# Both feed-forward blocks by one level of Strassen's scheme, seven block products, with a part of the norm factor on GpSimd

## The chip, the cores and the metric

The kernel runs on one core of a Trainium2 chip. The metric is the device time of one launch in microseconds. A core has TensorE (PE, matmuls; PEld is its weight load), VectorE (DVE), ScalarE (ACT) and GpSimd (POOL), which share the on-chip memory SBUF; matmul results land in PSUM, which GpSimd does not touch in this kernel. SyncE (SP) issues the transfers from HBM.

## What is computed

One inference step of a two-layer trunk on 512 prompt and 8 sample columns (T = 520). Layer 0 mixes by causal pooling and differential attention, layer 1 by a gated DeltaNet. Each layer ends with the feed-forward block that the change is about:

```python
D_MODEL, DEPTH, D_FF = 1024, 2, 2816

def rms_norm(x, g):
    y = xf * lax.rsqrt(jnp.mean(xf * xf, -1, keepdims=True) + EPS)
    return (y * g)

def swiglu(h, w_gu, w_d):
    gu = h @ w_gu
    return (jax.nn.silu(gu[..., :D_FF]) * gu[..., D_FF:]) @ w_d

for layer in range(DEPTH):
    ...
    hp = hp + yp
    hp = hp + swiglu(rms_norm(hp, norm_ffn[layer]), w_gate_up[layer], w_down[layer])
    hs = hs + swiglu(rms_norm(hs, norm_ffn[layer]), w_gate_up[layer], w_down[layer])
y_prompt = rms_norm(hp, norm_final)
```

## The kernel before

Activations lie with features on the 128 partitions and the T = 520 tokens in columns, in two chunks of CH = 260. A float32 product is made of three float16 ones: high half of the weight by high half and by low half of the activation, and low half of the weight by the high half. Weights come from HBM in float32 to `stage` (two slots). ScalarE writes the high half to `wh` (times 64, `next_split`), VectorE the low half to `wl` (`split_lo`, L1209: stage times 64 less wh). TensorE waits for both (`hi_ready`, `lo_ready`) and runs `product` (L1780): for each k of 128 input rows three operand pairs by two chunks, all added in PSUM. A slot is split again when its matmuls are done.

The work is a list of phases (`PHASES`): in0, out0, gu0, dn0, in1, out1, gu1, dn1. gu is gate and up (22 units of 2048 columns a partition, 2 tiles of 128 hidden rows each, 8 k), dn is down (8 units of 2816 columns, 1 tile each, 22 k). The norm factor `rstd` is not needed to start: activations enter gu only weighted by the norm's gains (`zh`, `zl`), TensorE computes the mean square behind the first tile (`statistics`, L1824), and VectorE multiplies the results by rstd when it takes them out of PSUM (L1444).

In gu, two hidden tiles are gate unit and up unit. VectorE takes four results out, ScalarE makes the Silu (L995) and the high half `fh` (L999), GpSimd the product gate times up (L575) and the low half `fl` (L578). In dn, VectorE adds the results to the residual `hT` (L1424, L1753), ScalarE weights and squares it for the next norm (L809, L802), GpSimd adds the squares (L534). The last tile of dn1 is done chunk by chunk (L2388), so that the last norm of the first chunk runs early; L1760 and L1766 are VectorE's part of it.

Each engine executes its own instructions in the order in which they are written. They wait for each other by semaphores.

## Time and profile before

| what | value |
|---|---|
| median of 3 runs | 1306.17 us (1305.79 to 1306.8) |
| profiled execution, first to last instruction (span) | 1304.2 us |
| TensorE busy | 1285.2 us (99%) |
| VectorE busy | 640.4 us (49%) |
| ScalarE busy | 501.9 us (38%) |
| GpSimd busy | 374.7 us (29%) |
| feed-forward of layer 0, by the timeline | 205.4 to 560.3 us |
| feed-forward of layer 1, by the timeline | 938.9 to 1295.1 us |

The profile is one execution. Busy time of an engine is the time in which one of its instructions ran; a matmul's row lasts longer than the spacing of matmuls, since they are pipelined. Idle time before an instruction is put down to what released it. The granted clock is 1.00 where TensorE runs at full speed (2.4 GHz) and 0.50 at half (1.2 GHz).

### The profile page before, as it was taken

The page shows a single profiled execution, that of the slowest core. Times are in us where ns is not written, and L with a number is a line of the kernel's source. Part 1 is how long each engine was busy: PE and PEld are TensorE (multiplying, and loading weights), DVE is VectorE, ACT ScalarE, POOL GpSimd, SP SyncE. Part 2 cuts the span into 40 slices and gives each one's busy share as a digit, 9 for nine tenths or more (in the row PEclk, how much of TensorE's full clock was granted, in tenths as well). Part 3 has the DMA queues.
Part 4 walks back from the last instruction along what each step waited for, and adds up shares of the span by engine and source line. Part 5 has one row for each costly group of instructions (what it writes and reads, how often), then busy time and mean ns, then how long its engine had stood idle before and what let it go on. Part 6 is the DMA issues. An engine that isn't in the chain of part 4 may idle for free.

```text
span 1304.2 us, 27642 instructions
## 1 busy us (share of the span) xinstructions
PE 1285.2 (99%) x11347; PEld 1077.4 (83%) x11347; DVE 640.4 (49%) x1038; ACT 501.9 (38%) x809; POOL 374.7 (29%) x584
## 2 busy tenths in 40 slices
...
GB/s 263 221 168 289 167 98 97 98 159 96 96 96 109 133 90 89 74 88 34 73 58 98 75 88 82 50 98 91 105 97 96 99 94 102 91 124 130 90 45 66
DMA packets 32139, 140.88 MB, mean 108 GB/s; under 512 B 4633, under 2 KB 6937, under 8 KB 20154
## 3 DMA queue, kind: packets, MB, share of 16 engines
...
## 4 chain that ended last, share of the span: by engine, by line
PE 91%; DVE 5%; ACT 2%; issue 1%; POOL 0%; DMA 0%; SPq 0%; DVEq 0%; POOLq 0%
PE P L1780 64%; PE P L2138 10%; PE P L2327 2%; PE P L2313 1%; PE P L2388 1%; PE P L2147 1%; PE P L1858 1%; PE P L2321 1%; DVE wl L1524 1%; PE P L2357 1%; PE P L2153 1%; PE P L1990 1%; PE P L2368 1%; PE P L2339 1%; PE P L1933 1%
## 5 line engine op out<-in xcount | busy, mean ns | idle before, releaser
L1780 PE MATMUL P<-zh,wh 128*128 128x260 f16 x1712 | 329.3, 273 | 2.4 <-DVE wl L1229 2.4
L1780 PE MATMUL P<-zl,wh 128*128 128x260 f16 x1712 | 329.2, 273 | 0.0
L1780 PE MATMUL P<-zh,wl 128*128 128x260 f16 x1712 | 329.1, 273 | 0.0
L1209 DVE SCALAR_TENSOR_TENSOR wl<-stage,wh 128x2048 f16<-128x2048 f32 (+1 forms) x75 | 185.3, 2471 | 195.3 <-ACT wh L793 192.8
L1780 PE MATMUL P<-arena,wh 128*128 128x260 f16 x1816 | 276.2, 274 | 0.9 <-DVE hT L1424 0.3
L1780 PEld LDWEIGHTS P<-arena,wh 128*128 128x128 f16 x1816 | 175.7, 97 | 28.6 <-issue 1.2
L1780 PEld LDWEIGHTS P<-zh,wh 128*128 128x128 f16 x1712 | 164.3, 97 | 34.2 <-issue 8.1
L1780 PEld LDWEIGHTS P<-zh,wl 128*128 128x128 f16 x1712 | 165.7, 97 | 25.7
L1780 PEld LDWEIGHTS P<-zl,wh 128*128 128x128 f16 x1712 | 165.5, 97 | 25.7
L1780 PE MATMUL P<-arena,wl 128*128 128x260 f16 x908 | 174.6, 273 | 0.0
L793 ACT ACTIVATE wh<-stage 128x2048 f16<-128x2048 f32 (+1 forms) x80 | 161.8, 2023 | 3.6 <-PE P L1780 3.6
L575 POOL TENSOR_TENSOR arena<-arena 128x520 f32<-128x520 f32 x44 | 56.5, 1284 | 361.0 <-DVE arena L1444 361.0
L1444 DVE TENSOR_TENSOR arena<-P,rstd 128x520 f32<-128x520 f32 x88 | 61.2, 696 | 171.9 <-PE P L1780 168.8
L999 ACT ACTIVATE arena<-arena 128x520 f32 (+1 forms) x44 | 28.0, 637 | 198.8 <-POOL arena L575 198.8
L1780 PEld LDWEIGHTS P<-arena,wl 128*128 128x128 f16 x908 | 88.0, 97 | 13.5
L534 POOL TENSOR_TENSOR ssq<-ssq,sq 128x520 f32<-128x520 f32 x27 | 36.8, 1365 | 212.1 <-ACT sq L802 211.9
L2138 PE MATMUL P<-zh,wh 128*128 128x260 f16 x448 | 86.6, 275 | 0.0
L2138 PE MATMUL P<-zl,wh 128*128 128x260 f16 x448 | 86.2, 273 | 0.0
L2138 PE MATMUL P<-zh,wl 128*128 128x260 f16 x448 | 86.1, 273 | 0.0
L995 ACT ACTIVATE arena<-arena 128x520 f32<-128x520 f32 x44 | 28.0, 637 | 129.6 <-DVE arena L1444 129.6
L809 ACT ACTIVATE zh<-hT,par 128x520 f16<-128x520 f32 x24 | 17.4, 726 | 120.9 <-DVE hT L1424 109.2
L1489 DVE SCALAR_TENSOR_TENSOR arena<-arena 128x512 f32<-128x512 f32 x72 | 58.0, 806 | 1.3
...
## 6 DMA issues: line engine op xcount, KB each, us to landing
stage<-w_gu SPq DMA_DIRECT2D x44, 1024.0 KB, 4.9
stage<-w_in SPq DMA_DIRECT2D x23, 1024.0 KB, 5.0
...
stage<-w_out SPq DMA_DIRECT2D x8, 1024.0 KB, 5.4
...
arena<-delta_state SPq DMA_DIRECT2D x8, 512.0 KB, 3.7
o_ds<-arena SPq DMA_DIRECT2D x8, 512.0 KB, 6.9
```

Source lines behind the costliest of these rows:

```text
L534: ins = nc.gpsimd.tensor_tensor(ssq[:, :], ssq[:, :], sq[:, k % 2, :], ADD)
L575: nc.gpsimd.tensor_tensor(gu[:, j, :], gt[:, j, :], ut[:, j, :], MUL).then_inc(prod_done, 1)
L793: nc.scalar.activation(wh[:, j, 0:words], stage[:, j, 0:words], ACT.Copy, scale=WS).then_inc(hi_ready, 1)
L809: nc.scalar.activation(zh[:, k, :], hT[:, k, :], ACT.Copy, scale=par[:, NORM[b] + k:NORM[b] + k + 1]).then_inc(z_hi, 1)
L995: nc.scalar.activation(gt[:, j, :], gt[:, j, :], ACT.Silu).then_inc(silu_done, 1)
L999: nc.scalar.activation(fh[:, bass.ds(2 * i + j, 1), :], gu[:, j:j + 1, :], ACT.Copy).then_inc(f_hi, 1)
L1209: nc.vector.scalar_tensor_tensor(out=wl[:, j, 0:words], in0=stage[:, j, 0:words], scalar=WS, in1=wh[:, j, 0:words], op0=MUL, op1=SUB).then ...
L1444: nc.vector.tensor_tensor(paired(dst[:, j, :]), pm[j], paired(rstd[:, :]), MUL).then_inc(pm_free, 1)
L1489: ins = nc.vector.scalar_tensor_tensor(out=c, in0=x[:, i:i + SEQ], scalar=cw[:, i, a:a + 1], in1=c, op0=MUL, op1=ADD)
L1780: mm = nc.tensor.matmul(pm[j][:, c, :], w[:, wslot, o:o + 128], x[:, k, c * CH:(c + 1) * CH], start=(k == first and w is wh and x is xh), ...
L2138: mm = nc.tensor.matmul(pm[0][:, c, :], w[:, u % 2, o:o + 128], x[:, k, c * CH:(c + 1) * CH], start=(k == 0 and w is wh and x is zh), stop ...
L2327: mm = nc.tensor.matmul(v_out[:, 128 * m:128 * m + 128], dt2_x[:, 128 * m:128 * m + 128], nt_z[:, 128 * m:128 * m + 128], start=True, stop ...
```

## The change

Each feed-forward matrix product is computed by one level of Strassen's scheme in Winograd's form: the weight is cut in 2 x 2 blocks, input rows by output columns (B11, B12, B21, B22), the activation in halves of its rows and in the two token chunks, and seven products of blocks replace eight. Four sums of weight blocks are needed (T1 to T4), four sums of activation blocks, and the results are signed sums of the seven.

- **Units.** NU = 19 units a layer: 11 for gate/up (256 columns of each block, 4 k; B11, B12 are gate and up for the first half of the rows) and 8 for down (128 columns, 6 or 5 k). Each has seven products, in the order B11, T3, T2, B21, T1, T4, B22.
- **Weights.** SyncE loads four blocks a unit; GpSimd makes T1 to T4 (`weight_sum`, L736); ScalarE and VectorE split all seven (`convert`, L1711) into a ring of five slots of 1024 columns in wh and wl. A slot is refilled when the product five places earlier is done (or before the seam to in1, by `RING`).
- **Activation.** After each output tile ScalarE weights it, VectorE forms the sums of halves, and both halves are split (`half_operands`), in place of one weighting and one low half.
- **Results, gate/up.** Products add up in PSUM where signs allow. ScalarE copies three of them out (`f_cp`), VectorE subtracts from or scales others (`finals`, `f_fin`). VectorE applies rstd to the gate, and to the first token chunk of up; GpSimd applies it to the second chunk of up (L743), then multiplies gate by up and makes the three sums for the down operands (`gated`). ScalarE and VectorE split seven operand blocks a tile pair (`low_parts`).
- **Results, down.** VectorE adds every partial product to the residual with its sign (`leave_quarter`), seven times a unit, 260 columns each.
- **Around it.** Small inputs of layer 1 (wab, gates, cw, masks, the first states) are loaded in the down stage of layer 0 instead of gate/up, some buffers lie elsewhere, and the second block starts only when the outputs of layer 1's state have landed (`outs`, 16 * 7). The end runs the second chunk first.

Core of the diff:

```diff
+KINDS = ("B11", "T3", "T2", "B21", "T1", "T4", "B22")
+OPERAND = (0, 3, 5, 1, 4, 2, 6)
+RING = [m % 5 for m in range(NB7 - 7)] + [2, 3, 4, 2, 3, 4, 2]
...
+                sp.wait_ge(stat_ready, (2, 4)[layer])
+                ffn_load("B22", 1, layer)
...
+                if kind == "T3":
+                    pool.wait_ge(ld1[p], first_load(p, n, layer))
+                    pool.wait_ge(ld2[p], second_load(p, n, layer))
+                    if n >= 1:
+                        pool.wait_ge(c_lo, base + 7 * (n - 1) + 2)
...
+                    pool.wait_ge(c_lo, base + 7 * n + 3)
+                    a, b = source("T2", n), source("B21", n)
+                nc.gpsimd.tensor_tensor(source(kind, n), a, b, ADD).then_inc(t_sum, 1)
...
+            def gated(n, layer):
...
+                pool.wait_ge(f_fin, FINALS * layer + 9 * n + 9)
+                nc.gpsimd.tensor_tensor(later, later, rstd[:, CH:T].unsqueeze(1).to_broadcast([128, 2, CH]), MUL
+                                        ).then_inc(prod_done, 1)
...
+                nc.gpsimd.tensor_tensor(g, g, u, MUL).then_inc(prod_done, 1)
...
+                nc.gpsimd.tensor_tensor(quad(u)[:, 0:2, :], x[:, 0:2, :], x[:, 1:4:2, :], SUB).then_inc(prod_done, 1)
...
+                nc.gpsimd.tensor_tensor(u[:, 2 * CH:3 * CH], g[:, 0:CH], u[:, CH:2 * CH], SUB).then_inc(prod_done, 1)
...
+                nc.gpsimd.tensor_tensor(u[:, 3 * CH:4 * CH], g[:, 2 * CH:3 * CH], u[:, 2 * CH:3 * CH], SUB
...
+            def convert(m, layer):
...
+                dve.wait_ge(c_hi, NB7 * layer + m + 1)
+                nc.vector.scalar_tensor_tensor(out=ringl[:, o:o + w], in0=source(KINDS[i], n), scalar=WS,
+                                               in1=ringh[:, o:o + w], op0=MUL, op1=SUB).then_inc(c_lo, 1)
...
+                for n in range(NU):
+                    for i in range(7):
+                        if n < NG and i >= 3:
+                            finals(n, i)
+                        if n >= NG:
+                            leave_quarter(n, i)
+                        for m in NEXT[7 * n + i]:
+                            convert(m, layer)
+                        if 1 <= n <= NG and i in (3, 4):
+                            low_parts(n - 1, i == 4)
...
+                        pe.wait_ge(c_lo, NB7 * layer + m + 1)
...
+                        for t in range(2 if n < NG else 1):
+                            room(n, i, t)
...
+                                for w, x in ((ringh, xh), (ringh, xl), (ringl, xh)):
+                                    mm = nc.tensor.matmul(bank, w[:, o:o + 128], x[:, k, :],
...
-            phase("gu0", zh, zl, z_ready(1), lambda: statistics(1))
-            phase("dn0", fh, fl, f_ready(0))
+            ffn(0)
+            pe.wait_ge(dn_out, LEAVES)
```

What the two engines beside TensorE do for two hidden tiles, in their order. GpSimd before, one pass of its loop over gate/up (L575 gate times up, L578 low half):

```order
L575 TENSOR_TENSOR arena<-arena 128x520
L573 REGISTER_ALU
L574 REGISTER_ALU
L575 TENSOR_TENSOR arena<-arena 128x520
L578 ISA
L578 TENSOR_TENSOR arena<-arena 128x520
```

GpSimd in the changed kernel, one unit in the middle of gate/up (L743 rstd on a chunk of up, L747 gate times up, L750 to L754 operand sums, L736 sums of weight blocks):

```order
L743 TENSOR_TENSOR arena<-arena,rstd 128x2x260
L747 TENSOR_TENSOR arena<-arena 128x1040
L750 TENSOR_TENSOR arena<-arena 128x520
L752 TENSOR_TENSOR arena<-arena 128x260
L754 TENSOR_TENSOR arena<-arena 128x260
L736 TENSOR_TENSOR stage<-stage,arena 128x1024
L736 TENSOR_TENSOR arena<-stage,sq 128x1024
L736 TENSOR_TENSOR stage<-stage 128x1024
L736 TENSOR_TENSOR stage<-stage,arena 128x1024
```

Four operations of 520 columns (the second low half follows) have become nine, with 6696 columns against 2080.

VectorE before, one pass over the same two tiles (L1444 results out of PSUM with rstd, L1209 low half of a weight unit):

```order
L1444 TENSOR_TENSOR arena<-P,rstd 128x520
L1441 REGISTER_ALU
L1444 TENSOR_TENSOR arena<-P,rstd 128x520
L1208 REGISTER_ALU
L1209 SCALAR_TENSOR_TENSOR wl<-stage,wh 128x2048
```

VectorE in the changed kernel, products 3 to 6 of a unit (L1726, L1730, L1734, L1737 results out of PSUM, L1711 low half of a weight block, L1749 to L1753 low halves of operands, L1742 rstd on the gate):

```order
L1726 TENSOR_TENSOR arena<-P,arena 128x260 x2
L1711 SCALAR_TENSOR_TENSOR wl<-arena,wh 128x1024
L1749 SCALAR_TENSOR_TENSOR arena<-arena 128x260
L1751 TENSOR_TENSOR arena<-arena 128x2x260
L1730 TENSOR_TENSOR arena<-P,arena 128x260 x2
L1711 SCALAR_TENSOR_TENSOR wl<-stage,wh 128x1024
L1753 TENSOR_TENSOR arena<-arena 128x4x260
L1734 TENSOR_TENSOR arena<-P,arena 128x260 x2
L1742 TENSOR_TENSOR arena<-arena,rstd 128x1040
L1711 SCALAR_TENSOR_TENSOR wl<-arena,wh 128x1024
L1737 TENSOR_TENSOR arena<-P,rstd 128x260 x2
L1711 SCALAR_TENSOR_TENSOR wl<-stage,wh 128x1024 x2
```

The last row's second entry belongs to product 0 of the next unit. Products 0 to 2 carry one L1711 each and nothing else; the low halves of the operands (L1749 to L1753) and rstd on the gate lie with the results at products 3 to 5.

## Rows read from the trace of the kernel before

**Rows 1.** Page, part 1: busy us (share of the span) and instructions.
```profile
PE 1285.2 (99%) x11347; PEld 1077.4 (83%) x11347; DVE 640.4 (49%) x1038; ACT 501.9 (38%) x809; POOL 374.7 (29%) x584
```
**Rows 2.** Page, part 4: the chain that ended last, by engine and by line.
```profile
PE 91%; DVE 5%; ACT 2%; issue 1%; POOL 0%; DMA 0%; SPq 0%; DVEq 0%; POOLq 0%
PE P L1780 64%; PE P L2138 10%; PE P L2327 2%; PE P L2313 1%; PE P L2388 1%; PE P L2147 1%; PE P L1858 1%; PE P L2321 1%; DVE wl L1524 1%; PE P L2357 1%; PE P L2153 1%; PE P L1990 1%; PE P L2368 1%; PE P L2339 1%; PE P L1933 1%
```
**Rows 3.** Busy time by stretch, 50 us of gate/up in layer 1; clock, DMA share last.
```profile
core 0: us, PE busy (x) PEld busy (x) DVE busy (x) ACT busy (x) POOL busy (x), PEclk, DMA share, GB/s
1000.00:1050.00 50.00, 50.00 (x450) 43.31 (x448) 15.10 (x13) 13.52 (x15) 12.72 (x11) 1.00 0.30 105
```
**Rows 4.** Timeline of TensorE, start of gate/up in layer 0: start, duration, line.
```profile
205.38 0.38 PE L1780 MATMUL P<-zh,wh 128*128 128x260 f16 x2
...
210.74 1.04 PE L1824 MATMUL P<-ssq,onesD 128*128 128x260 f32 x4
211.61 0.39 PE L1780 MATMUL P<-zh,wh 128*128 128x260 f16 x2
```
**Rows 5.** Timeline of TensorE: end of block 0, both ends of block 1.
```profile
560.26 0.38 PE L1780 MATMUL P<-zh,wh 128*128 128x260 f16 x2
...
938.89 0.38 PE L1780 MATMUL P<-zh,wh 128*128 128x260 f16 x2
...
1294.86 0.27 PE L2388 MATMUL P<-arena,wl 128*128 128x260 f16 x1
```
**Rows 6.** GpSimd's groups by shape: count, busy us, mean ns of one.
```profile
L575 POOL TENSOR_TENSOR arena<-arena 128x520 f32<-128x520 f32 x44 | 56.5, 1284 | 361.0 <-DVE arena L1444 361.0
...
L731 POOL TENSOR_TENSOR arena<-arena 128x1024 f32<-128x1024 f32 x8 | 15.2, 1897 | 30.7 <-ACT arena L1077 30.7
...
L687 POOL TENSOR_TENSOR arena<-arena 128x16 f32<-128x16 f32 x16 | 3.4, 216 | 0.0
```
**Rows 7.** VectorE's groups by shape, the same columns.
```profile
L1209 DVE SCALAR_TENSOR_TENSOR wl<-stage,wh 128x2048 f16<-128x2048 f32 x59 | 135.9, 2303 | 144.2 <-ACT wh L793 141.7 <-ACT wh L832 2.4
...
L1229 DVE SCALAR_TENSOR_TENSOR wl<-stage,wh 128x512 f16<-128x512 f32 x4 | 2.7, 686 | 0.6 <-ACT wh L842 0.6
...
L1760 DVE SCALAR_TENSOR_TENSOR hT<-P,hT 128x260 f32<-128x260 f32 x2 | 0.9, 428 | 8.0 <-PE P L2388 8.0
```
**Rows 8.** ScalarE's groups by shape, the same columns.
```profile
L793 ACT ACTIVATE wh<-stage 128x2048 f16<-128x2048 f32 x64 | 121.3, 1895 | 3.6 <-PE P L1780 3.6
```
**Rows 9.** Timeline of VectorE, output phase of layer 1: start, duration, line.
```profile
919.50 0.76 DVE L1221 SCALAR_TENSOR_TENSOR zl<-hT,par,zh 128x520 f16<-128x520 f32 x1
...
924.14 2.56 DVE L1209 SCALAR_TENSOR_TENSOR wl<-stage,wh 128x2048 f16<-128x2048 f32 x1
926.62 3.48 DVE L1221 SCALAR_TENSOR_TENSOR zl<-hT,par,zh 128x520 f16<-128x520 f32 x2
```
**Rows 10.** Timeline of GpSimd at the same place, and one such addition alone.
```profile
192.28 1.29 POOL L534 TENSOR_TENSOR ssq<-ssq,sq 128x520 f32<-128x520 f32 x1 [4.73 <-ACT sq L802]
...
922.91 1.63 POOL L534 TENSOR_TENSOR ssq<-ssq,sq 128x520 f32<-128x520 f32 x1
925.39 4.15 POOL L534 TENSOR_TENSOR ssq<-ssq,sq 128x520 f32<-128x520 f32 x2 [0.85 <-ACT sq L802]
```
**Rows 11.** Timelines of GpSimd and VectorE, input phase of layer 1.
```profile
772.56 1.28 POOL L762 TENSOR_TENSOR arena<-arena 128x512 f32<-128x512 f32 x1
772.82 0.70 DVE L1471 TENSOR_TENSOR arena<-P,rstd 128x520 f32<-128x520 f32 x1 [0.18 <-PE P L2138]
...
782.75 1.05 POOL L642 TENSOR_TENSOR arena<-arena 128x520 f32<-128x520 f32 x1
783.33 1.03 DVE L1524 SCALAR_TENSOR_TENSOR wl<-stage,wh 128x512 f16<-128x512 f32 x1
783.75 0.66 POOL L624 COPY arena<-arena 128x8 f32<-128x8 f32 x1
```
**Rows 12.** Busy time by stretch, near start and end; the clock is third from last.
```profile
8.00:12.00 4.00, 2.84 (x24) 2.28 (x25) 3.57 (x6) 4.00 (x9) 0.00 (x0) 1.00 1.02 392
...
1298.00:1300.00 2.00, 0.00 (x0) 0.00 (x0) 2.00 (x7) 0.00 (x0) 0.00 (x0) 0.64 0.38 128
```
**Rows 13.** Page, part 6: transfers, KB each, median us from issue to landing.
```profile
stage<-w_gu SPq DMA_DIRECT2D x44, 1024.0 KB, 4.9
...
arena<-delta_state SPq DMA_DIRECT2D x8, 512.0 KB, 3.7
```

More of the change, by code:

```diff
@@ L39 @@
 OUT_ROWS = (3, 4, 2, 0, 1, 5, 6, 7)
+FFN_ROWS = (tuple(range(8)), OUT_ROWS)
 NPG = PAST // PAGE
@@ L60, with k_range, block_words, product_count @@
 UNITS = _u
+NG, NU = 11, 19
+KINDS = ("B11", "T3", "T2", "B21", "T1", "T4", "B22")
+OPERAND = (0, 3, 5, 1, 4, 2, 6)
+NB7 = 7 * NU
+RING = [m % 5 for m in range(NB7 - 7)] + [2, 3, 4, 2, 3, 4, 2]
+PREV = [max((i for i in range(m) if RING[i] == RING[m]), default=None) for m in range(NB7)]
+NEXT = {k: [m for m in range(NB7) if PREV[m] == k] for k in range(NB7)}
+PRODUCTS, FINALS, LEAVES, COPIES = 14 * NG + 7 * (NU - NG), 9 * NG, 7 * (NU - NG), 6 * NG
+SUMS = [("T3", 0), ("T1", 0), ("T2", 0), ("T3", 1), ("T1", 1), ("T4", 0)]
+for _n in range(NU):
+    SUMS += [(k, i) for k, i in (("T2", _n + 1), ("T3", _n + 2), ("T1", _n + 2), ("T4", _n + 1)) if i < NU]
+SUM_AT = {s: i + 1 for i, s in enumerate(SUMS)}
+def k_range(n):
+    return (0, 4) if n < NG else ((0, 6), (6, 11))[(n - NG) % 2]
+def block_words(n):
+    return 1024 if n < NG else 128 * (k_range(n)[1] - k_range(n)[0])
+def product_count(m):
+    n, i = divmod(m, 7)
+    return 14 * n + 2 * i + 2 if n < NG else 14 * NG + 7 * (n - NG) + i + 1
+def halves(rows):
+    events, come = [], []
+    for k in rows:
+        come.append(k)
+        new = [("A", k)] if k < 4 else []
+        p = k % 4
+        if p in come and p + 4 in come:
+            new.append(("B", p))
+        events.append(new)
+    return events
 LEVELS = 6
@@ new lines, in hybrid_trunk, with source @@
+        A3 = [arena[:, AS_AT + 1024 * i:AS_AT + 1024 * i + 1024] for i in range(3)]
+        Z4 = [arena[:, ZX_AT + 768 * i:ZX_AT + 768 * i + 768] for i in range(4)]
+        E2 = [stage[:, i, 2048:2816] for i in range(2)]
+        def source(kind, n):
+            p = n % 2
+            at = {"T1": "B12", "T4": "T2"}
+            kind = at[kind] if kind in at else kind
+            if n <= 12:
+                s = {"B11": S5[3 * p], "B12": S5[1 + 3 * p], "B22": (A3[0], sqf)[p], "B21": A3[1], "T3": A3[2],
+                     "T2": S5[2]}[kind]
+            else:
+                s = {"B11": Z4[p], "B12": Z4[2 + p], "B22": E2[p], "B21": A3[1], "T3": A3[2], "T2": A3[0]}[kind]
+            return s[:, 0:block_words(n)]
@@ L458, in _, with ffn_load @@
-            stream(w_gu[0], "gu0", skip=8)
-            stream(w_dn[0], "dn0")
-            for u in range(FIRST_UNIT["in1"], FIRST_UNIT["in1"] + 2):
-                weights(w_in1, u, u % 2, u - FIRST_UNIT["in1"], WORDS[u])
+            def ffn_load(kind, n, layer):
+                p = n % 2
+                i, j = int(kind[1]) - 1, int(kind[2]) - 1
+                dst = source(kind, n)
+                if n < NG:
+                    src = w_gu[layer][2 * n + j][:, 1024 * i:1024 * i + 1024]
+                else:
+                    a, b = k_range(n)
+                    src = w_dn[layer][2 * ((n - NG) // 2) + j].rearrange("p (k two c) -> p two k c", two=2, c=128)[
+                        :, i, a:b, :]
+                    dst = dst.rearrange("p (k c) -> p k c", c=128)
+                sp.dma_start(dst, src).then_inc(ld3 if kind == "B21" else ld2[p] if kind == "B22" else ld1[p], 16)
@@ L772, in _ @@
                     key_terms(p)
[L773 to L775 removed]
+            ffn(1)
         @block.scalar
```

735 lines of the change are left out of this document (478 added, 257 removed).

## Prediction

> **What bounds the kernel now.** I read the engine shares first: TensorE is busy 99% of the span, GpSimd 29%, VectorE 49% [rows 1]. Then the chain that ended last: 64% of the span lies on L1780, the matmul line of `product`, and VectorE, the next engine, has 5% [rows 2]. Then a table of stretches: in 50 us of the gate/up phase TensorE never stops (450 matmuls, granted clock 1.00), while VectorE works 15.1 us, ScalarE 13.5 and GpSimd 12.7 [rows 3]. So feed-forward time is a count of matmuls times a spacing. The spacing: 48 matmuls of 128x260 run from 205.38 to 210.74, which is 5.36 / 48 = 0.1117 us [rows 4]. A layer has 44 x 8 x 3 x 2 = 2112 matmuls in gate/up and 8 x 22 x 3 x 2 = 1056 in down; 3168 x 0.1117 = 353.9, with 0.87 for the norm statistics 354.8, and the blocks run from 205.38 to 560.26 (354.9) and from 938.89 to 1295.1 (356.2) [rows 4, 5]. Together 711.1 of the 1304.2 us.
>
> **What the change takes off TensorE.** A gate/up unit (two hidden tiles, gate and up) becomes seven products of 4 x 2 x 3 = 24 matmuls: 168 instead of 192, so 168 x 0.1117 = 18.8 us, and 2.68 us a product. Eleven units are 206.4 us. The down stage has 4 units of 126 and 4 of 105 matmuls: 924 x 0.1117 = 103.2. A layer's floor on TensorE is 309.6 us, 44.2 less than 353.9, 88.5 for both.
>
> **What it adds beside TensorE, for one gate/up unit.** Durations of sizes that the trace lacks are put on a line through two that it has.
> - GpSimd adds two tiles: 16 columns take 0.216 us and 520 take 1.284 [rows 6], 2.12 ns a column, which makes 2.35 us for 1024 columns, 2.39 for 1040 and 0.73 for 260. Four weight sums (9.4) and the gate work (norm factor on 520 columns 1.28, gate times up on 1040 2.39, sums of 520, 260 and 260: 1.28 + 0.73 + 0.73, together 6.4) make 15.8 us in nine operations. The lowest row for 1024 columns is L731, 1.90 [rows 6], whose second input is one column spread over 128; by it the four sums are 1.8 less, 14.0 in all. I take the line, as the sums have two full tiles like L575.
> - VectorE: the low half of a weight block took 0.686 us for 512 columns and 2.30 for 2048 [rows 7], so 1.22 for 1024, seven times 8.5. Low halves of the new operands (260, 520, 1040 columns) 0.42 + 0.70 + 1.24 = 2.4, norm factor on 1040 columns 1.24, eight reads of PSUM of 260 columns at 0.43 [rows 7] 3.4. Sum 15.6.
> - ScalarE: seven high halves at half of 1.90 [rows 8] 6.8, with copies, Silu and operand halves some 12.6. It stays under 18.8.
>
> Each engine alone fits under 18.8 us. If they ran freely beside each other, TensorE would still set the pace.
>
> **They don't run freely.** In the trace VectorE's low half L1221 takes 0.76 us when GpSimd is idle (at 919.50), and L534 1.29 (at 192.28). From 926.62 two L1221 take 3.48, and beside them two L534 take 4.15 from 925.39 [rows 9, 10]. Put in a line: L1209 ends at 926.7, and from there addition, low half, addition, low half end at 930.10: 3.40 us for a nominal 4.09. They took turns, one whole instruction after another, and each handover hid about 0.17. It shows again at 783: L1524 (0.686 alone) takes 1.03 beside L642, and a copy of 8 columns queued behind it takes 0.66 [rows 11]. What does not take part: VectorE's operation from PSUM and one tile of SBUF, 0.70 as always beside GpSimd's L762 [rows 11].
> The Trainium skill, SBUF — State Buffer, section "SBUF: two separate sides", says that VectorE with two SBUF inputs and GpSimd hold a shared port pair exclusively for a whole instruction, so that "the other fully blocks"; the trace agrees, except that about 0.17 us of an instruction lies outside the turn. By that rule without the handover a unit's sum below would be 27.9, by the rows 24.5.
>
> So in a unit eleven VectorE operations with two SBUF inputs (8.5 + 2.4 + 1.24 = 12.1 us) and nine of GpSimd (15.8) take turns: 27.9 - 20 x 0.17 = **24.5 us**, over the 18.8 of TensorE. Before, this could not show: the same two hidden tiles (21.4 us) hold two low halves of 2.30 and four short GpSimd operations.
> The turn must also idle at times, so I follow VectorE, which executes in order. Own work 15.6; it waits out GpSimd's 15.8 - 9 x 0.17 = 14.3, less 3.4 that run beside its PSUM reads: 26.5. Walking through one unit adds two holds. The low halves at product 3 wait for ScalarE's three operand copies (0.4 + 0.6 + 1.2), which wait for GpSimd's last gate sum; and GpSimd's T3, T1 and T4 of the next unit may only start when the old T3 and T2 are converted at products 3 and 4, so they fall together on the half of the unit in which VectorE has the most to do. That walk gives 27.8 to 28.9. I take **27.5** between 26.5 and 28.9, and keep 24.5 to 29.5 for the range. Behind a held VectorE queue the next weight block's low half, for which TensorE waits.
>
> **Down stage.** GpSimd: four sums of 768 or 640 columns, on average 1.68, 6.7 us. VectorE: seven low halves of 0.88 and seven leaves of 0.43, 9.2. Turns: 6.7 + 6.2 - 11 x 0.17 = 11.0, under TensorE's 12.9 a unit. Since a bank is read by VectorE one product (1.8 us) before TensorE reuses it, a turn of 1.7 in front of a leave can cost some tenths. Three of eight units also carry two GpSimd squares (2 x 1.28), and in layer 0 mask work and two low halves. 103.2 to 120; I take **110**.
>
> **Ends.** Start of a block: before, the statistics cost 0.87 and nothing else. Now only the first two products (5.4 us) can run before the last output tile has been weighted, summed and split (some 7 us: 0.7, 0.73, three sums of 0.42, 0.9, 0.62, a block's 1.0 and 1.2), and T4 of unit 0 comes only after B22 of unit 1, whose load is issued when the statistics are done (landing about 3.7 us [rows 13]) and three additions (7.1): about 21 us, where TensorE would want it at 15. That makes unit 0 about as long as the others; I count it as 27.5. Into layer 1's input projection, the low half of its first weights (2.30) follows VectorE's last leave: +2.9 instead of nothing. Before the second block all engines now wait for the state outputs to land: 0 to 4, I take 2. The tail after the last matmul (9 us to 1304.2) changes by under 1; the moved small loads of layer 1 hide under the down stage.
>
> **The sum.** A layer: 11 x 27.5 + 110 = 412.5; both 825.0; with 4.9 at the ends 829.9, against 711.1: +118.8. The profiled execution becomes 1423.0. The median stood 2.0 above the profiled span (1306.2 to 1304.2), so **1425 us**.
>
> **Rivals.**
> 1. *TensorE stays the bound* (turns don't hold it). Eleven units of 18.8, unit 0 8 us longer, down 104: 318 a layer, with 4.9 at the ends 641, 70 less: 1236 us, faster. For it: TensorE has five blocks of stock, and each engine alone is under 18.8. Against: the turns of rows 9 to 11 are whole instructions and their sum is 24.5. It decides at U = 22.0 us a unit (11 U + 110 + 2.5 = 354.8): below, the change wins. Chance 10%.
> 2. *The turns bind but GpSimd is quicker*, at L731's rate: 24.5 - 1.8 = 22.7 a unit, down 104, giving about 1307 to 1345. Chance 7%.
> 3. *The clock falls.* TensorE would work 18.8 of 27.5 us, in pieces. The granted clock was 1.00 from 8 to 12 us with 2.84 of 4 us busy, and 0.64 from 1298 to 1300, after its last matmul had ended at 1296.8 [rows 12]. If it fell to half, a product would take up to 5.4 us; 8.7 us of slack hide three such products a unit; all seven make 37.5 and some 1645 us in all. The waits I expect are about 1.2 us each, so 5%.
> 4. *The transfers don't keep up.* The bytes are the same and now come in 512 KB pieces; 1 MB landed in 4.9 us [rows 13]. It changes nothing I can price over the range.
>
> **How the numbers follow.** Turns bind as forecast: 78%, 1425. Its own ends: 24.5 and 104 a layer give 2 x 373.5 + 5 - 711 = +41, 1347; 29.5 and 120 give +183, 1489. With rivals 1 to 3 at 10, 7 and 5%, a range of 1345 to 1490 leaves about 2 in 10 out. Faster by over 0.2% (about what can be told from no change) is rival 1 and what falls a little under rival 2's end: 12%; within 0.2%: 2%; slower: 86%.
>
> **What would show it.** Right: in gate/up, TensorE busy about 70% in the table of stretches, waiting for L1711 (VectorE's low half); L1711 of 1024 columns at a mean near 2 us against 1.22 undisturbed; GpSimd's L736 near 3; spacing of units 27.5. Wrong: L1711 near 1.2 beside a working GpSimd, units of 18.8 (rival 1), or a granted clock under 0.9 in those stretches (rival 3). Wrong in size only: down units over 15 us, or over 5 us of idle TensorE at either start.

## The result, and the profile after

| | before | after |
|---|---|---|
| median | 1306.2 us | 1471.0 us (1470.9 to 1471.9) |
| profiled span | 1304.2 us | 1470.2 us |
| TensorE, VectorE, GpSimd busy | 1285.2, 640.4, 374.7 us | 1264.0, 1190.4, 853.2 us |

The changed kernel is slower, by a ratio of 1.126 (95% interval 1.125 to 1.128): 166.0 us more between the two profiled spans. TensorE, which the change relieves, is busy only 21 us less, partly at a lower clock; VectorE is busy nearly twice as long. The page of after, parts 1 and 4, beside [rows 1, 2]:

```profile
PE 1264.0 (86%) x10559; PEld 1030.1 (70%) x10559; DVE 1190.4 (81%) x1555; ACT 686.5 (47%) x1179; POOL 853.2 (58%) x757
...
DVE 40%; PE 35%; issue 8%; ACT 7%; POOL 7%; DMA 3%; DVEq 0%; POOLq 0%; ACTq 0%; SPq 0%
```

The chain that ended last was 91% TensorE's and is now 40% VectorE's. A stretch of gate/up in layer 0. Before, TensorE never stopped: its busy time is 100.00 in the same 100 us of layer 0, and 50 of 50 in layer 1 [rows 3].

```profile
core 0: us, PE busy (x) PEld busy (x) DVE busy (x) ACT busy (x) POOL busy (x), PEclk, DMA share, GB/s
290.00:390.00 100.00, 78.81 (x624) 64.56 (x623) 98.49 (x75) 42.72 (x63) 76.62 (x35) 0.88 0.23 73
```

VectorE is busy 98.5 of 100 us. Its groups by shape, with GpSimd's (mean ns of one behind the comma), stand against [rows 6, 7], where the line through two sizes gave 1.22 us for L1711's 1024 columns and 2.35 for L736's:

```profile
L1711 DVE SCALAR_TENSOR_TENSOR wl<-stage,wh 128x1024 f16<-128x1024 f32 x88 | 205.2, 2349 | 29.0 <-ACT wh L1057 29.0
...
L1711 DVE SCALAR_TENSOR_TENSOR wl<-arena,wh 128x1024 f16<-128x1024 f32 x56 | 122.3, 2184 | 0.5 <-ACT wh L1057 0.5
L736 POOL TENSOR_TENSOR stage<-stage,arena 128x1024 f32<-128x1024 f32 x34 | 98.3, 2892 | 22.7 <-DVE wl L1711 22.6
...
L747 POOL TENSOR_TENSOR arena<-arena 128x1040 f32<-128x1040 f32 x22 | 70.0, 3181 | 1.7
```

One unit on VectorE's timeline, from the low half of one down operand (L1753) to the next, 26.35 us later:

```profile
328.87 1.23 DVE L1753 TENSOR_TENSOR arena<-arena 128x1040 f16<-128x1040 f32 x1
330.02 0.75 DVE L1734 TENSOR_TENSOR arena<-P,arena 128x260 f32<-128x260 f32 x2
330.88 2.53 DVE L1742 TENSOR_TENSOR arena<-arena,rstd 128x1040 f32<-128x1040 f32 x1
333.33 1.21 DVE L1711 SCALAR_TENSOR_TENSOR wl<-arena,wh 128x1024 f16<-128x1024 f32 x1
334.47 0.75 DVE L1737 TENSOR_TENSOR arena<-P,rstd 128x260 f32<-128x260 f32 x2
335.50 5.51 DVE L1711 SCALAR_TENSOR_TENSOR wl<-stage,wh 128x1024 f16<-128x1024 f32 x2 [0.27 <-ACT wh L1057]
340.93 2.30 DVE L1711 SCALAR_TENSOR_TENSOR wl<-arena,wh 128x1024 f16<-128x1024 f32 x1
343.16 1.75 DVE L1711 SCALAR_TENSOR_TENSOR wl<-stage,wh 128x1024 f16<-128x1024 f32 x1
344.83 0.75 DVE L1726 TENSOR_TENSOR arena<-P,arena 128x260 f32<-128x260 f32 x2
345.51 3.41 DVE L1711 SCALAR_TENSOR_TENSOR wl<-arena,wh 128x1024 f16<-128x1024 f32 x1
...
349.18 2.84 DVE L1751 TENSOR_TENSOR arena<-arena 128x520 f16<-128x520 f32 x1
351.94 0.75 DVE L1730 TENSOR_TENSOR arena<-P,arena 128x260 f32<-128x260 f32 x2
352.61 2.69 DVE L1711 SCALAR_TENSOR_TENSOR wl<-stage,wh 128x1024 f16<-128x1024 f32 x1
355.22 1.23 DVE L1753 TENSOR_TENSOR arena<-arena 128x1040 f16<-128x1040 f32 x1
```

L1711 on 1024 columns takes 1.21 us or 3.41. Against 1.24 for L1742, 1.21 for L1711 and 0.69 for L1751 when they run alone, the rows show 1.29 + 3.16 + 1.09 + 0.54 + 2.20 + 2.15 + 1.48 = 11.9 us of stretch; 0.3 is idle, and 14.2 is own work. Every pair of PSUM reads takes 0.75, stretched by nothing. GpSimd works beside each stretched instruction; at 333.33 and 334.47 it does not. And TensorE, in the same unit, waits once, at product 6 (products are counted from 0), for a read of PSUM that stands behind the stretched instructions:

```profile
352.50 0.59 PE L2465 MATMUL P<-arena,wh 128*128 128x260 f16 x2 [4.67 <-DVE arena L1730]
```

### The profile page after: what moved, and what is told of

It reads as the page before. It is cut to its first block, busy times and chain, and to the rows that moved or that the text cites. A ratio compares the mean times of both kernels' runs of the same rounds, so it can differ in the third digit from the quotient of the medians.

```text
span 1470.2 us, 26828 instructions
## 1 busy us (share of the span) xinstructions
PE 1264.0 (86%) x10559; PEld 1030.1 (70%) x10559; DVE 1190.4 (81%) x1555; ACT 686.5 (47%) x1179; POOL 853.2 (58%) x757
## 4 chain that ended last, share of the span: by engine, by line
DVE 40%; PE 35%; issue 8%; ACT 7%; POOL 7%; DMA 3%; DVEq 0%; POOLq 0%; ACTq 0%; SPq 0%
DVE wl L1711 20%; PE P L2514 9%; PE P L2465 6%; PE P L2092 6%; DVE arena L1751 3%; POOL arena L736 3%; DVE arena L1742 3%; ACT wh L1057 2%; DMA stage<-w_dn 2%; DVE arena L1753 2%; PE P L2703 1%; POOL stage L736 1%; DVE wl L1472 1%; DVE wl L1870 1%; DVE arena L1726 1%
## 5 line engine op out<-in xcount | busy, mean ns | idle before, releaser
L2465 PE MATMUL P<-arena,wh 128*128 128x260 f16 x2288 | 436.0, 295 | 157.9 <-DVE arena L1730 99.8
L2465 PE MATMUL P<-arena,wl 128*128 128x260 f16 x1144 | 336.5, 294 | 0.0
L1711 DVE SCALAR_TENSOR_TENSOR wl<-stage,wh 128x1024 f16<-128x1024 f32 (+2 forms) x116 | 249.8, 2167 | 34.2 <-ACT wh L1057 34.2
L1711 DVE SCALAR_TENSOR_TENSOR wl<-arena,wh 128x1024 f16<-128x1024 f32 (+2 forms) x138 | 225.7, 1636 | 28.8 <-ACT wh L1057 28.6
L2465 PE MATMUL P<-zh,wh 128*128 128x260 f16 x704 | 195.0, 277 | 4.0 <-DVE wl L1711 4.0
L2465 PE MATMUL P<-zh,wl 128*128 128x260 f16 x704 | 193.4, 275 | 0.0
L2465 PE MATMUL P<-zl,wh 128*128 128x260 f16 x704 | 193.4, 275 | 0.0
L1057 ACT ACTIVATE wh<-arena 128x1024 f16<-128x1024 f32 (+2 forms) x138 | 123.0, 894 | 143.9 <-PE P L2465 103.1
L1057 ACT ACTIVATE wh<-stage 128x1024 f16<-128x1024 f32 (+2 forms) x116 | 114.1, 985 | 64.0 <-POOL stage L736 34.9
L736 POOL TENSOR_TENSOR stage<-stage,arena 128x1024 f32<-128x1024 f32 (+2 forms) x40 | 111.8, 2794 | 25.5 <-DVE wl L1711 25.3
L2514 PE MATMUL P<-zh,wh 128*128 128x260 f16 x448 | 86.5, 274 | 0.0
L2514 PE MATMUL P<-zl,wh 128*128 128x260 f16 x448 | 86.1, 273 | 0.0
L2514 PE MATMUL P<-zh,wl 128*128 128x260 f16 x448 | 86.1, 273 | 0.0
L2092 PE MATMUL P<-arena,wh 128*128 128x260 f16 x496 | 77.2, 278 | 10.3 <-DVE wl L1472 7.9
L736 POOL TENSOR_TENSOR arena<-arena,stage 128x768 f32<-128x768 f32 (+1 forms) x24 | 45.0, 1877 | 60.6 <-DMA stage<-w_dn 35.7
```

The lines of the kernel that those rows point to most:

```text
L736: nc.gpsimd.tensor_tensor(source(kind, n), a, b, ADD).then_inc(t_sum, 1)
L1057: nc.scalar.activation(ringh[:, o:o + block_words(n)], source(kind, n), ACT.Copy, scale=WS).then_inc(c_hi, 1)
L1711: nc.vector.scalar_tensor_tensor(out=ringl[:, o:o + w], in0=source(KINDS[i], n), scalar=WS, in1=ringh[:, o:o + w], op0=MUL, op1=SUB).then_ ...
L2092: mm = nc.tensor.matmul(pm[j][:, c, :], w[:, wslot, o:o + 128], x[:, k, c * CH:(c + 1) * CH], start=(k == first and w is wh and x is xh), ...
L2465: mm = nc.tensor.matmul(bank, w[:, o:o + 128], x[:, k, :], start=(i in (0, 1, 3) and k == a and w is ringh and x is xh), stop=(k == z - 1 ...
L2514: mm = nc.tensor.matmul(pm[0][:, c, :], w[:, u % 2, o:o + 128], x[:, k, c * CH:(c + 1) * CH], start=(k == 0 and w is wh and x is zh), stop ...
```

## The experiments

Unit is the spacing of most gate/up units in layer 0, between the last reads of PSUM (L1737 in after); Start the time at which these reads begin in unit 0 of layer 0; Down the time from the last of them to the last leave of the down stage, layers 0 and 1; TensorE's own work is 18.8 for a unit and 103.2 for a down stage. e1, e2 and e3 were run once, e5 twice, after and the others four times.

| kernel | run, us | Unit | Start | Down |
|---|---|---|---|---|
| before | 1306.2 | 21.4 for the same | | 118 |
| after | 1471.0 | 26.35 | 255.5 | 124.1, 122.5 |
| e2_sum16 | 1309.2 | 20.1 | 246.9 | 107.6, 108.5 |
| e3_low16 | 1350.7 | 21.6 to 23.8 | 252.1 | 104.7, 109.0 |
| e4_t4first | 1461.3 | 26.35 | 253.4 | 123.9, 122.0 |
| e5_warm | 1470.6 | 26.37 | 255.7 | 123.3, 121.6 |
| e6_norm_dve | 1456.1 | 25.65 | 255.6 | 123.0, 121.1 |
| e7_sum_dve | 1430.1 | 25.26 | 247.1 | 122.0, 116.3 |
| e8_all_dve | 1399.1 | 23.67 | 247.8 | 118.8, 117.4 |
| e9_order | 1485.9 | 27.27 | 255.5 | 121.7, 119.9 |
| e10_free_sums | 1291.4 | 19.55 to 20.2 | 243.1 | 107.5, 106.2 |

Down before is worked out: 8 x 22 x 6 matmuls at 0.1117 [rows 4]. The theory: VectorE's queue holds TensorE, and is made of its own work and of the turns that it waits out for GpSimd. Rivals: VectorE is simply full of its own work; the fallen clock sets the time; the order of a queue does.

### e1_turns: the turns by themselves

A kernel of its own, with none of the network's work, that runs eight instructions at a time. VectorE runs `low` in stages 1 and 3, `psum` in 4 and 5, `copy` in 6 and 7; GpSimd runs `add` in stages 2, 3, 5, 7 and 8, and adds a tile to itself in 9; ScalarE makes high halves in 8:

```diff
+            def low(i):
+                return nc.vector.scalar_tensor_tensor(out=vo[:, i, :], in0=va[:, :], scalar=64.0, in1=vb[:, :], op0=MUL, op1=SUB)
+            def psum(i):
+                return nc.vector.tensor_tensor(two(vc[:, i, :]), P[:, :, :], two(vp[:, :]), MUL)
+            def copy(i):
+                return nc.vector.tensor_copy(vc[:, i, :], va[:, :])
...
+            def add(i):
+                return nc.gpsimd.tensor_tensor(po[:, i, :], pa[:, :], pb[:, :], ADD)
```

> A kernel by itself that leaves the whole network out: nine stages of eight like instructions of 1024 columns, every stage begun when all engines have ended the one before. Stages: 1 VectorE's low half (two SBUF inputs) alone, 2 GpSimd's addition alone, 3 both, 4 VectorE from PSUM and one SBUF tile alone, 5 the same beside GpSimd's addition, 6 VectorE's copy of one SBUF tile alone, 7 beside the addition, 8 ScalarE's high half beside the addition, 9 GpSimd's addition of a tile to itself. By the theory of turns: stage 1 about 8 x 1.15 = 9.2 us, stage 2 about 8 x 2.3 = 18.6, stage 3 their sum less the handovers, 27.8 - 16 x 0.17 = 25.1, stages 5 and 8 as long as stage 2 (18.6). If the two engines only share bandwidth or slow each other a little: stage 3 under 21 us. Nothing decides stage 7 yet.

The table of stretches, one for each of the nine stages (busy us and count of VectorE, ScalarE, GpSimd):

```profile
core 0: us, DVE busy (x) ACT busy (x) POOL busy (x), PEclk, DMA share, GB/s
7.00:17.00 10.00, 9.17 (x8) 0.16 (x1) 0.44 (x1) 1.00 0.00 0
16.50:35.00 18.50, 0.00 (x0) 0.00 (x0) 18.41 (x8) 1.00 0.00 0
35.00:61.45 26.45, 24.18 (x8) 0.00 (x0) 26.33 (x8) 1.00 0.00 0
61.50:70.68 9.18, 9.14 (x8) 0.00 (x0) 0.00 (x0) 1.00 0.00 0
70.70:89.25 18.55, 9.13 (x8) 0.00 (x0) 18.45 (x8) 1.00 0.00 0
89.25:94.20 4.95, 4.91 (x8) 0.00 (x0) 0.00 (x0) 1.00 0.00 0
94.20:116.40 22.20, 19.91 (x8) 0.00 (x0) 22.06 (x8) 1.00 0.00 0
116.40:134.95 18.55, 0.00 (x0) 7.68 (x8) 18.43 (x8) 1.00 0.00 0
135.00:149.90 14.90, 0.00 (x0) 0.00 (x0) 14.84 (x8) 1.00 0.00 1
```

Eight low halves take 9.17 us, eight additions 18.41, and together they take 26.4 (from 35.05 to 61.43), not 18.4: a pair begins every 3.28 us. That is over the 25.1 expected. The rows of the two alone last 1.22 and 2.34, so 0.14 us of each lies outside its turn, against 0.17 in the prediction; but instructions of one engine also begin some 0.04 to 0.08 before the last row ends (a low half every 1.14, an addition every 2.30), and the expectation took 0.17 off these spacings, from which only 0.08 of each goes. With PSUM as an input nothing is lost: VectorE 9.14 and 9.13, GpSimd 18.41 and 18.45. Beside ScalarE's high halves GpSimd takes 18.43, as expected. The turns are there without the network.

### e2_sum16, e3_low16: one side of the turns taken away

e2 leaves out most of the weight sums from unit 1 on, e3 most of the low halves of weights from the sixth block on:

```diff
-                nc.gpsimd.tensor_tensor(source(kind, n), a, b, ADD).then_inc(t_sum, 1)
+                w = block_words(n) if n == 0 else 16
+                nc.gpsimd.tensor_tensor(source(kind, n)[:, 0:w], a[:, 0:w], b[:, 0:w], ADD).then_inc(t_sum, 1)
```
```diff
+                w = w if m < 5 else 16
```

> The changed kernel with GpSimd's weight sums on 16 columns in place of 1024, 768 or 640 (all but unit 0 of each layer); the weights of T1 to T4 are then wrong, all else runs as before. Theory of turns: GpSimd's part of a gate/up unit falls from 15.8 to about 7.3 us, the turns sum to 12.1 + 7.3 - 3.4 = 16.0, under TensorE's 18.8; VectorE's own 15.6 with waits stays at 19 to 20. Units 26.35 -> 19 to 20, down stage 123 -> 106 to 110, run 1270 to 1300 us. Rival, that VectorE's own chain (ScalarE's copies, results, conversions in order) sets the unit whatever GpSimd does: units stay over 24, run over 1420.

> The changed kernel with VectorE's low halves of the weight blocks on 16 columns (all but the first five of each layer), so that most of the low weight half is stale; GpSimd's work is whole. Theory of turns: VectorE 15.6 -> 8.5 us a unit, of which 5.0 in turns; GpSimd 15.8 plus those turns is 19 to 20.5 a unit, near TensorE's 18.8. Run 1280 to 1320 us. Rival, that GpSimd is the bound by its own speed and by its waits for conversions: units over 24, run over 1420.

1309.2 us (profiled span 1307.5) and 1350.7. Both fell by 120 us or more, as of the two only the turns theory allows, but both stayed above the ranges, by 9 and by 31. In e2 the unit (20.1) and the down stage (108) came about as expected; the time is left in the starts, where unit 0 with what lies ahead of it still took 42 us in layer 0 and 52 in layer 1. In e3 the unit stayed at 21.6 to 23.8, where 19 to 20.5 was expected: GpSimd, busy 74 of 100 us, waits there for VectorE's conversions (1.48 us at 337.29) and for a transfer (3.29 at 330.96), which its sum did not hold. In e2, work taken from GpSimd alone brings the mean of VectorE's L1711 on `stage` from 2349 to 2061 ns, that on `arena` from 2184 to 1423, and the unit from 26.35 to 20.1. VectorE was not full of its own work.

### e5_warm: the clock

Forty matmuls into an unused bank ahead of product 6's wait, in units 1 to 10:

```diff
+                        if 1 <= n < NG and i == 6:
+                            for _ in range(40):
+                                nc.tensor.matmul(P[:, 4, 0:CH], ..., xh[:, 0, :], start=True, stop=True)
```

> The changed kernel with 40 more matmuls of 128x260 (4.5 us) in each gate/up unit from the second on, ahead of the wait before product 6, into a PSUM bank that nobody reads. They fill the longest idle stretch of TensorE. In the changed kernel the granted clock stood at 0.66 to 0.9 in every second 10 us there. If the clock has no part in the unit's 26.35 us (VectorE is busy throughout): clock near 1.0, units unchanged, run 1471 +- 3 us. If the half clock holds VectorE up: units 1 to 3 us shorter, run 1410 to 1450. If TensorE has no slack: units longer by up to 4.5, run to 1560.

1470.6 us. The same stretch, first of after, then of e5:

```profile
400.00:410.00 10.00, 4.80 (x23) 3.36 (x24) 9.90 (x10) 2.14 (x3) 7.41 (x4) 0.69 0.01 2
```
```profile
400.00:410.00 10.00, 8.72 (x80) 7.43 (x78) 10.00 (x9) 2.43 (x3) 7.42 (x4) 1.00 0.01 3
```

The granted clock goes from 0.69 to 1.00, VectorE works on as before, and the unit stays at 26.37. The lower clock after TensorE's stops is real and costs nothing in these units: the matmuls that it slows are inside the time that VectorE needs. Unit 0 and the down stages were left alone.

### e4_t4first: the order at the start of a block

```diff
-SUMS = [("T3", 0), ("T1", 0), ("T2", 0), ("T3", 1), ("T1", 1), ("T4", 0)]
+SUMS = [("T3", 0), ("T1", 0), ("T2", 0), ("T4", 0), ("T3", 1), ("T1", 1)]
```

> The changed kernel, with the GpSimd sum T4 of unit 0 written ahead of T3 and T1 of unit 1, in both layers. In the trace of after, T4 of unit 0 ran from 233.12 to 235.46 us behind T3 of unit 1, which had waited for the load of B22 of unit 1; ScalarE stood for 11.22 us at the conversion of T4, and TensorE for 10.46 behind ScalarE's copies out of PSUM. Theory (the long start is that order on one queue): T4 of unit 0 is ready some 10 us earlier, TensorE's stop of 10.46 us shrinks to 1 to 4 us, each layer gains 6 to 10 us, the run takes 1451 to 1459 us, and the spacing of later units stays at 26.35. Rival (the start is long because VectorE and GpSimd have too much to do there): TensorE waits as long for something else, less than 3 us a layer gained, 1465 to 1471.

What it is about, in after, layer 0 (TensorE, GpSimd, ScalarE):

```profile
241.20 0.59 PE L2465 MATMUL P<-arena,wh 128*128 128x260 f16 x2 [10.46 <-ACT arena L1072]
```
```profile
228.39 2.35 POOL L736 TENSOR_TENSOR arena<-stage,sq 128x1024 f32<-128x1024 f32 x1 [6.10 <-DMA sq<-w_gu]
230.82 2.34 POOL L736 TENSOR_TENSOR stage<-stage 128x1024 f32<-128x1024 f32 x1
233.12 2.34 POOL L736 TENSOR_TENSOR stage<-stage,arena 128x1024 f32<-128x1024 f32 x1
```
```profile
235.54 1.06 ACT L1057 ACTIVATE wh<-stage 128x1024 f16<-128x1024 f32 x1 [11.22 <-POOL stage L736]
236.51 0.65 ACT L1072 ACTIVATE arena<-P 128x260 f32<-128x260 f32 x2
```

T4 of unit 0 stands behind two sums for unit 1, whose block B22 arrives late; ScalarE waits for it in front of the copy that frees TensorE's bank. With the order turned the run took 1461.3: 9.7 less, where the theory wanted 12 to 20 and the rival 6 at most; it lies between the two. The stop of 10.46 is gone (longest wait of that kind 2.5), but VectorE then has low halves of up to 3.37 us beside the same three sums, and the stop for L1730 in unit 1 grows from 5.4 to 7.1 (layer 1: 5.5 to 7.8). So about half of that stop was the order's; that the rest is the turns' is read from the trace.

### e6_norm_dve: one operation moved back

```diff
-                nc.gpsimd.tensor_tensor(later, later, rstd[:, CH:T]..., MUL).then_inc(prod_done, 1)
+                    if i == 6:
+                        nc.vector.tensor_tensor(later, later, rstd[:, CH:T]..., MUL).then_inc(prod_done, 1)
```

> The changed kernel, with the norm factor on the second chunk of up (520 columns) put back from GpSimd to VectorE, at product 6 of each unit, where VectorE already treats the first chunk. Nothing is left out. GpSimd loses 1.28 us a unit, VectorE gains about 0.62 to 0.7. Theory (VectorE's queue consists of its own work and of the turns of GpSimd that it waits out): the sum falls by 0.4 to 0.6 us a unit, spacing 25.8 to 26.0 instead of 26.35, run 1457 to 1465 us. Rival (VectorE is simply full, GpSimd's turns cost it nothing): spacing 27.0, run about 1486 us.

1456.1 us, unit 25.65: 0.70 less, a little more than expected (0.4 to 0.6). The move of the norm factor to GpSimd, the part of the change named in its title, costs 15 us instead of saving any: GpSimd takes 1.28 where VectorE takes 0.69, and VectorE waits it out.

### e7_sum_dve and e8_all_dve: GpSimd relieved, VectorE loaded

e7 moves the four weight sums of every unit to VectorE (`weight_sum` with `nc.vector`), e8 the gate work too (`gated` with `nc.vector`). Both also make T4 of unit 0 ahead of T3 and T1 of unit 1, as e4 does, so up to some 10 us of their gain can be that order's; the spacing of units is free of it, as e4 kept it at 26.35:

```diff
+                        if i == 3:
+                            weight_sum("T3", n + 2, layer)
+                            weight_sum("T1", n + 2, layer)
...
+                        if i == 1 and 1 <= n <= NG:
+                            gated(n - 1, layer)
```

> The changed kernel, with all four weight sums of every unit moved from GpSimd to VectorE, which adds two tiles of 1024 columns in about 1.15 us, GpSimd in 2.35. Nothing is left out. VectorE gets 4.6 us more of its own in a gate/up unit, GpSimd 9.4 less. Theory (turns): VectorE's chain is 15.6 + 4.6 + GpSimd's gate work of 6.4 less handovers and what lies beside PSUM reads = 22 to 24 us a unit instead of 26.35, a down unit comes near TensorE's 12.9, and the run takes 1330 to 1375 us. Rival (VectorE is full for a reason other than the turns): 26.35 + 4.6 = 31 us a unit, and a run of 1560 to 1590 us. Either way over the 1306 of the kernel before, since the break-even is 22.0 us a unit.

> The kernel of run e7, and the gate work moved from GpSimd to VectorE as well (norm factor on the second chunk of up, gate times up, three sums), at product 1 of the next unit, so that in gate/up GpSimd does nothing. Nothing is left out. In e7 a unit of 25.26 us held 5.3 us in which VectorE's instructions were stretched beside GpSimd's 6.4. Theory (turns): those 5.3 go, and 0.69 + 1.23 + 0.69 + 0.42 + 0.42 = 3.45 come, 3.1 with their overlaps: spacing about 23.1 us, run 1375 to 1400. So a slow engine would help best by doing nothing. Rival (VectorE is full of its own work and GpSimd costs it nothing): spacing 28.4, run about 1500.

1430.1 and 1399.1. For e7 both expectations missed, though the sign was the theory's: the unit is 25.26, neither 22 to 24 nor 31. The timelines of VectorE and GpSimd in one unit of e7 say why (there L1675 is the low half of a weight block, L1703 a weight sum, L716 to L727 the gate work):

```profile
323.75 5.51 DVE L1675 SCALAR_TENSOR_TENSOR wl<-stage,wh 128x1024 f16<-128x1024 f32 x2 [0.27 <-ACT wh L1021]
329.37 2.12 DVE L1703 TENSOR_TENSOR stage<-stage,sq 128x1024 f32<-128x1024 f32 x1
331.41 1.76 DVE L1675 SCALAR_TENSOR_TENSOR wl<-arena,wh 128x1024 f16<-128x1024 f32 x1
333.09 1.75 DVE L1675 SCALAR_TENSOR_TENSOR wl<-stage,wh 128x1024 f16<-128x1024 f32 x1
```
```profile
323.56 1.29 POOL L716 TENSOR_TENSOR arena<-arena,rstd 128x520 f32<-128x520 f32 x1 [15.05 <-DVE arena L1728]
324.93 3.26 POOL L720 TENSOR_TENSOR arena<-arena 128x1040 f32<-128x1040 f32 x1
328.26 2.15 POOL L723 TENSOR_TENSOR arena<-arena 128x520 f32<-128x520 f32 x1
330.49 1.60 POOL L725 TENSOR_TENSOR arena<-arena 128x260 f32<-128x260 f32 x1
332.17 1.60 POOL L727 TENSOR_TENSOR arena<-arena 128x260 f32<-128x260 f32 x1
```

GpSimd's five operations come in one burst from 323.56 to 333.77, in which VectorE has no read of PSUM; it waits out 3.2 + 0.9 + 0.5 + 0.5 = 5.1 of their 6.4. My 22 to 24 had counted on some of them lying beside such reads. With them gone (e8) GpSimd rests in all of gate/up and the run is 31 us faster still, where a merely full VectorE would have lost 3.1 us a unit. The unit became 23.67, not 23.1, and the run at 1399.1 is at the upper end of what was expected. VectorE's rows in such a unit: seven low halves at 1.22, four sums at 1.23, eight reads of PSUM in pairs at 0.76, low halves of operands 2.34, norm factor 1.24, gate work 3.49. They overlap a little, so VectorE is busy 95.0 of 100 us there, and the unit is nearly all its own work.

### e9_order: VectorE's queue in another order

```diff
-                        if 1 <= n <= NG and i in (3, 4):
-                            low_parts(n - 1, i == 4)
+                        first = 3 if n == NG else 4
+                        if 1 <= n <= NG and i in (first, first + 1):
+                            low_parts(n - 1, i > first)
```

> The changed kernel, with VectorE's two pieces of low halves of the down operands (0.42 + 0.69 us and 1.24 us undisturbed) one product later, at products 5 and 6 of a unit instead of 4 and 5 (unit 11 as it was). Nothing is left out. In after TensorE stood 4.7 us in each unit for the leaves of product 5 (line L1730 of after), which stand in VectorE's queue behind those pieces. Theory (VectorE's queue is full, whatever its order): TensorE waits elsewhere, spacing 26.35 within 0.4, run 1463 to 1478. Rival (the order of that queue sets the pace): the stop shrinks by some 3 us, spacing 23 to 25, run 1405 to 1440.

1485.9 us, unit 27.27: outside both, and slower (the expectation counts products from 1). VectorE now waits once in each unit, for a conversion whose sum came late, behind GpSimd's gate work:

```profile
352.89 2.21 DVE L1711 SCALAR_TENSOR_TENSOR wl<-stage,wh 128x1024 f16<-128x1024 f32 x1 [3.42 <-ACT wh L1057]
```

In after that idle time was 0.3. TensorE's stop at product 6 did go with the pieces that stood in front of L1730 (at most 0.5 us is left of it), but another came in its place, at product 1 of the next unit, for the reads of L1734, in front of which the pieces now stand:

```profile
360.82 0.38 PE L2466 MATMUL P<-zh,wh 128*128 128x260 f16 x1 [6.05 <-DVE arena L1734]
```

So TensorE waits elsewhere, as the theory said, and the rival's gain does not come. But "whatever its order" was too strong: order decides how much of a full queue's time is idle, 3 us more here.

### e10_free_sums: what would be left

e8, with most of the weight sums left out after the first unit of each layer:

```diff
+                w = block_words(n) if n == 0 else 16
+                nc.vector.tensor_tensor(source(kind, n)[:, 0:w], a[:, 0:w], b[:, 0:w], ADD).then_inc(t_sum, 1)
```

> The kernel of run e8 (weight sums and gate work on VectorE, GpSimd idle in gate/up), and the four weight sums of every unit but the first of a layer made on 16 of their 1024 columns only, so that most of the blocks T1 to T4 is left out: what the scheme would give if the weight sums cost these engines nothing. In e8 a unit of 23.67 us held four sums at 1.23. Theory (VectorE's own work is what remains of the bound): 23.67 less 4 times some 1.1 is about 19.3 us a unit, near TensorE's 18.8, the down stage some 10 us a layer shorter than e8's 118, and the run takes 1399 - 88 - 21 = about 1290 us (1280 to 1300), for the first time under the 1306 of before, by about 1%. Rival (something else still holds TensorE, such as the turn from the last leave through Silu and ScalarE's conversions, which no engine's load shows): 21 us a unit and more, a run over 1325 us.

1291.4 us, inside what was expected, and a ratio of 0.989 (0.988 to 0.991) to the kernel before. TensorE is busy again:

```profile
290.00:390.00 100.00, 95.65 (x856) 82.68 (x854) 93.24 (x143) 58.25 (x86) 0.00 (x0) 1.00 0.33 109
```

So even with sums that cost nothing the scheme brings 15 us of the 88.5 that TensorE saves; units of 19.6 to 20.2, the starts and the down stage take the rest. Of the variants that leave nothing out none was faster than before.

## Why the prediction came out as it did

The time was 1471.0 where 1425 was forecast, inside 1345 to 1490, and slower as forecast. By its terms, from the profiled spans (a unit ends with its last reads of PSUM, the down stage with its last matmul):

| term | predicted | measured, layer 0 and 1 | difference |
|---|---|---|---|
| unit 0 and what lies ahead (with 2 for the outputs in layer 1) | 27.5, 29.5 | 51.0, 59.4 | +53.4 |
| ten units | 275 each | 258.6, 258.5 | -32.9 |
| down | 110 each | 123.0, 121.6 | +24.6 |
| start of in1, tail | 2.9 | 3.1, 1.9 | +2.1 |

Together +47.2, from +118.8 to +166.0. The table is better read by line than by sum: errors of opposite sign offset each other. That the time stayed inside the range was in part luck: without the 32.9 that the units gave back it would have been 1504.

**The mechanism was right.** VectorE and GpSimd take turns on whole instructions (e1), taking either side away frees 120 to 162 us (e2, e3), and operations moved from the slower engine to the full one make the kernel faster (e6, e7, e8). L1711 at 2.35 and 2.18 us and L736 at 2.89 and 2.73 are near the figures of "what would show it"; TensorE is busy 79%, not 70, since part of its matmuls ran at a lower clock (168 in 26.35 us, at 0.1117, would be 71%). It waits by name less for L1711 than for L1730, a read of PSUM queued behind it.

**A unit: 27.5 predicted, 26.35 measured.** VectorE's chain of 26.5 was right to 0.2, by two offsets: own work is 14.2, not 15.6, because an instruction starts some 0.08 us before its predecessor's row ends; and the stretch is 11.9, not 10.9. What failed is the step after it, the walk through a unit with two holds that gave 27.8 to 28.9: VectorE idles 0.3 us. The holds fall into time that it spends waiting for turns anyway: the copies that L1749 waits for, which follow GpSimd's last gate sum at 345.51, are made while L1711 is stretched to 3.41. The last two units, in which the sums ahead are already those of the smaller down blocks, took 25.3 and 22.6.

**The start: the largest miss.** The sentence was that the last output tile takes some 7 us and T4 is there at about 21. VectorE, layer 0:

```profile
205.24 3.36 DVE L1711 SCALAR_TENSOR_TENSOR wl<-stage,wh 128x1024 f16<-128x1024 f32 x1
208.53 1.21 DVE L1711 SCALAR_TENSOR_TENSOR wl<-arena,wh 128x1024 f16<-128x1024 f32 x1
209.66 0.69 DVE L1680 SCALAR_TENSOR_TENSOR hT<-P,hT 128x520 f32<-128x520 f32 x1
...
216.02 0.69 DVE L1680 SCALAR_TENSOR_TENSOR hT<-P,hT 128x520 f32<-128x520 f32 x1
...
223.04 1.21 DVE L1711 SCALAR_TENSOR_TENSOR wl<-stage,wh 128x1024 f16<-128x1024 f32 x1
```

Two output tiles were still to be taken out (L1680), not one, each a chain of 6.4 to 7.0 us between VectorE and ScalarE, and the low halves of the first two blocks (4.6) stood in front of both. So the statistics came at 222.3 instead of some 212, T4 was there 30 us after the block's start and not 21, and its order (e4) and the turns of the sums did the rest: TensorE stood 4.0, 6.5 and 10.5 us, and had a low granted clock after each stop (0.64 from 208 to 212, 0.72 from 224 to 228, 0.50 from 240 to 244); e5 left unit 0 alone, so what that cost there is open. In layer 1 another 7.9 came before unit 0, for the low half of the last weights of out1 (L1472), behind the new operand work. That queue was not in the prediction. Of the start's excess, e4 shows the order's part (5.0 in layer 0, where its profile's output phase already ran 2.9 later than after's, and 6.2 in layer 1, from its output phase on); where GpSimd is relieved (e2, e7, e8, e10; the last three with e4's order in them) Start is 8 to 12 us earlier. The two tiles in series are read from the trace; no run changed them.

**Down: 110 predicted, 122 measured.** By the sum of its turns a unit of 11.0 would hide under TensorE's 12.9; it took 15.4. The mean hides a chain. GpSimd, one unit of layer 0 (it waits 4.21 in the same way at 560.35):

```profile
576.62 1.85 POOL L736 TENSOR_TENSOR arena<-arena,stage 128x640 f32<-128x640 f32 x1 [4.45 <-DMA stage<-w_dn]
578.55 4.62 POOL L736 TENSOR_TENSOR arena<-arena 128x640 f32<-128x640 f32 x2
```

Three sums wait for one transfer, then come together; ScalarE waits for the last of them (3.89 us at 583.26), VectorE for ScalarE (2.30 at 584.14), and the next leave stands behind that low half. The first down unit alone costs 5.49 us, where GpSimd's gate burst of the last gate/up unit runs. The prediction had "some tenths" for a turn in front of a leave; in all TensorE waited 34.9 us for leaves. With short sums, or short low halves, and the same transfers the stage took 105 to 109 us, so the transfers alone don't hold it. No run changed the transfers; the chain is read from the trace.

**The small terms.** In1 began after a wait of 2.88 us, as said. Waiting for the state outputs ahead of the second block cost nothing (2 was taken): layer 1's output phase began 80.8 us later than before, exactly the first block's excess. The tail grew by 1.9, where under 1 was said.

**The rivals.** TensorE as the bound (1236): no, not even e10 comes near it. Its decision point, 22.0 us a unit with 110 for down, was too kind: e2 has 20.1 and 108 and is no faster than before, for unit 0 with what lies ahead of it took 42 us there in layer 0 and 52 in layer 1, where the break-even had counted 22. A quicker GpSimd: its addition of 1024 columns takes 2.30 in e1, near the line's 2.35; a tile added to itself takes 1.86 there (stage 9), so the 1.90 of L731, whose second input is one column, is no rate for two full tiles. The clock: it did fall, to 0.88 in the stretch shown, under the 0.9 that was to speak for rival 3; e5 shows that it cost nothing in these units, so this sign could not tell a cause from a consequence. Of the signs of a wrong size both came, down units over 15 us (15.4) and over 5 us of idle TensorE at a start.
